# Routed experts' scatter as two fp32r products, with the expert's output rows split into a high and a low part

### What is the reference?

```python
def swiglu(x, w_gate, w_up, w_down):
    return (jax.nn.silu(x @ w_gate) * (x @ w_up)) @ w_down

def moe_swiglu(x, router, w_gate, w_up, w_down):
    logits = (x @ router).astype(jnp.float32)
    top_logits, top_idx = lax.top_k(logits, TOP_K_EXPERTS)
    top_w = jax.nn.softmax(top_logits, axis=-1)
    gates = jnp.sum(jax.nn.one_hot(top_idx, N_EXPERTS, dtype=jnp.float32) * top_w[..., None], axis=-2)
    gates = gates.astype(x.dtype)
    out = jnp.zeros_like(x)
    for e in range(N_EXPERTS):
        out = out + gates[..., e:e + 1] * swiglu(x, w_gate[e], w_up[e], w_down[e])
    return out
```

### What was edited?

The transposed 0/1 matrix and the expert's output rows become fp32r tiles. ScalarE writes the rounded rows `yhi`, VectorE subtracts them from PSUM to get `ylo`, and a new semaphore `kept_low`, raised after the two subtractions, replaces `kept` for TensorE. Each f32 scatter matmul becomes two fp32r matmuls, low part first, accumulated in the same bank.

```diff
-    pick, pickT, sg, hrow, y = scratch(K, st, [P, TT, CAP], [CAP, 2, T], [CAP, 2, 512], [CAP, 2, 512], [CAP, D])
+    pick, sg, hrow = scratch(K, st, [P, TT, CAP], [CAP, 2, 512], [CAP, 2, 512])
...
+    pickT, yhi, ylo = (new(n, *shape)[0:CAP] for n, shape in (
+        ("picked_rows", (2, T)), ("y_high", (D,)), ("y_low", (D,))))
...
         def scatter(e, half):
             if half == 0:
-                pe.wait_ge(S["kept"].h, e + 1)
+                pe.wait_ge(S["kept_low"].h, e + 1)
                 pe.wait_ge(S["split"].h, e + 2 if e < NE - 1 else e + 1)
             for m in (2 * half, 2 * half + 1):
                 if m == 3:
                     pe.wait_ge(S["added"].h, 4 * e + 1)
-                nc.tensor.matmul(K.ps[5 + m % 3][:, :], pickT[:, e % 2, m // 2 * P:(m // 2 + 1) * P],
-                                 y[:, m % 2 * 512:(m % 2 + 1) * 512], start=True, stop=True).then_inc(S["spread"].h, 1)
+                for part, ys in enumerate((ylo, yhi)):
+                    last = nc.tensor.matmul(K.ps[5 + m % 3][:, :], pickT[:, e % 2, m // 2 * P:(m // 2 + 1) * P],
+                                            ys[:, m % 2 * 512:(m % 2 + 1) * 512], start=(part == 0), stop=(part == 1))
+                last.then_inc(S["spread"].h, 1)
...
                     if s == 0 and e:
-                        pe.wait_ge(S["kept"].h, e)
+                        pe.wait_ge(S["kept_low"].h, e)
...
                 for h in range(2):
-                    last = nc.scalar.activation(y[:, h * 512:(h + 1) * 512], K.ps[2 + h][0:CAP, :], ACT.Copy)
+                    last = nc.scalar.activation(yhi[:, h * 512:(h + 1) * 512], K.ps[2 + h][0:CAP, :], ACT.Copy)
                 last.then_inc(S["kept"].h, 1)
...
+            if p == N - 1:
+                dve.wait_ge(S["kept"].h, e + 1)
+                for h in range(2):
+                    c = slice(h * 512, (h + 1) * 512)
+                    last = V.tensor_tensor(ylo[:, c], K.ps[2 + h][0:CAP, :], yhi[:, c], ALU.subtract)
+                last.then_inc(S["kept_low"].h, 1)
```

More of the change, by code:

```diff
@@ L71, in __init__ @@
             "picked", "gathered", "rounded", "split", "high", "done", "gated", "hidden", "flipped", "turned", "low",
-            "kept", "spread", "added")}
+            "kept", "kept_low", "spread", "added")}
         self.front = {n: Sig(sem(f"front_{n}")) for n in (
```

### What did one profiled run look like?

One profiled execution on the slowest core, in us unless ns is written; L12 is line 12 of the kernel. 1 busy time (PEld: TensorE's weight loads), 2 busy tenths in 40 slices (PEclk: granted clock), 3 DMA queues, 4 the chain that ended last, 5 costly groups with the idle time before them and its releaser, 6 DMA issues. The chain is left out here.

```text
span 3340.4 us, 38468 instructions
## 1 busy us (share of the span) xinstructions
PE 2973.3 (89%) x15372; PEld 2271.3 (68%) x15372; DVE 1865.6 (56%) x2265; ACT 1396.6 (42%) x1786; POOL 13.5 (0%) x13
## 2 busy tenths in 40 slices
PE   6999599795899999999999789999778998889797
PEld 4799498675667676676676544548667776757796
DVE  3555444334788887888888530205444554345675
ACT  3211244232666666676666411213133333343554
POOL 0000000000000000000000000000000000000000
PEclk9999799897899999999999888899679999999898
DMA  4300245331798898998899895120012222210352
GB/s 156 135 1 1 76 152 183 133 114 66 297 350 331 339 350 320 348 347 329 340 352 344 321 420 197 57 76 4 1 51 84 88 89 76 88 45 20 122 188 76
DMA packets 95036, 589.98 MB, mean 177 GB/s; under 512 B 20464, under 2 KB 21488, under 8 KB 25488
## 3 DMA queue, kind: packets, MB, share of 16 engines
q1 hardware_dynamic: 91840, 581.22, 46.4%
q10 hardware_dynamic: 3024, 6.33, 0.5%
HBM read 586.46 MB, written 1.05 MB: 176 GB/s over the span
## 5 line engine op out<-in xcount | busy, mean ns | idle before, releaser
L1807 DVE TENSOR_TENSOR s_w_low<-weight_ring,s_w_high 128x2048 fp32r<-128x2048 f32 x336 | 759.6, 2289 | 136.9 <-ACT s_w_high L1746 133.0
L1746 ACT ACTIVATE s_w_high<-weight_ring 128x2048 fp32r<-128x2048 f32 x336 | 629.7, 1908 | 139.1 <-PE bank L1727 116.5
L248 DVE TENSOR_TENSOR s_w_low<-weight_ring,s_w_high 128x1024 fp32r<-128x1024 f32 x238 | 289.3, 1221 | 200.0 <-ACT s_w_high L233 199.9
L1727 PE MATMUL bank<-s_w_high,s_x_low 128*96 128x512 f32 x896 | 364.1, 406 | 7.6 <-DVE s_w_low L1807 7.6
L233 ACT ACTIVATE s_w_high<-weight_ring 128x1024 fp32r<-128x1024 f32 x238 | 249.6, 1052 | 282.8 <-PE bank L490 282.8
L490 PE MATMUL bank<-s_x_high,s_w_low 128*128 128x256 f32 (+1 forms) x1056 | 341.1, 323 | 29.4 <-DVE s_w_low L248 29.4
L1727 PE MATMUL bank<-s_w_high,s_x_high 128*96 128x512 f32 x896 | 359.1, 401 | 0.0
L1727 PE MATMUL bank<-s_w_low,s_x_high 128*96 128x512 f32 x896 | 357.3, 399 | 0.0
L490 PE MATMUL bank<-s_x_low,s_w_high 128*128 128x256 f32 (+1 forms) x1056 | 339.5, 321 | 0.0
L490 PE MATMUL bank<-s_x_high,s_w_high 128*128 128x256 f32 (+1 forms) x1056 | 339.2, 321 | 0.0
L344 PE MATMUL bank<-s_w_high,s_x_low 128*128 128x512 f32 x544 | 220.2, 405 | 56.8 <-DVE s_w_low L248 56.8
(11 more groups left out here) (437 smaller groups left out, 4297.6 us busy)
## 6 DMA issues: line engine op xcount, KB each, us to landing
weight_ring<-moe_w SPq DMA_DIRECT2D x336, 1024.0 KB, 6.3
weight_ring<-ada_w SPq DMA_DIRECT2D x48, 1024.0 KB, 12.8
weight_ring<-ffn_up SPq DMA_DIRECT2D x44, 1024.0 KB, 4.8
weight_ring<-ffn_w_in SPq DMA_DIRECT2D x22, 1024.0 KB, 4.8
weight_ring<-ffn_down SPq DMA_DIRECT2D x22, 1024.0 KB, 4.8
weight_ring<-ffn_w_down SPq DMA_DIRECT2D x11, 1024.0 KB, 4.8
weight_ring<-w_rkv_cols SPq DMA_DIRECT2D x8, 1024.0 KB, 8.2
weight_ring<-moba_qk SPq DMA_DIRECT2D x8, 1024.0 KB, 4.8
```

The costliest lines, as they stand in the source:

```text
L248: K.nc.vector.tensor_tensor(self.lo[:, b, :], self.source(c, i), self.hi[:, b, :], ALU.subtract)\
L1727: last = nc.tensor.matmul(o, xs[:, e % 2, k, :], ws[:, b, c], start=(k == 0 and m == 0), stop=(k == KT - 1 and m == 2))
L1746: nc.scalar.activation(halves(whi, kind, n, i), raw(kind, n, i), ACT.Copy).then_inc(S["high"].h, 1)
L1807: V.tensor_tensor(halves(wlo, kind, n, i), raw(kind, n, i), halves(whi, kind, n, i), ALU.subtract)\
```

### What were the times without the change?

| | |
|---|---|
| time, median of 3 runs | 3338.43 us |
| profiled execution, its own time | 3342.58 us |
| span of that execution | 3340.4 us |
| PE busy (TensorE matmul) | 2973.3 us (89%) |
| DVE busy (VectorE) | 1865.6 us (56%) |
| ACT busy (ScalarE) | 1396.6 us (42%) |
| L1684, the four scatter matmuls of eight experts | 64 records, median 592 ns |
| first and last scatter record | 989.6 and 1887.7 us |

### What happened to the run time?

New time over old: 0.9964, so close to no change.

| | before | after |
|---|---|---|
| time, median of 18 runs each | 3341.38 us (3330.72 to 3347.58) | 3329.43 us (3313.97 to 3335.71) |
| ratio, with its 95% interval | | 0.9964 (0.9952 to 0.9976), 8 to 16 us less |
| profiled execution, its own time | 3342.58 us | 3316.07 us |
| its span | 3340.4 us | 3314.0 us |
| DVE busy | 1865.6 us | 1876.1 us |

A forecast was written before the change was run, and what follows sets the result against it. TensorE was taken to bound the experts' stage, busy 128.28 of 130 us per expert. Seven experts at 1.2 us save 8.4 us and the stage's end loses 0.9 us: -7.5 us, 3330.9 us, range 3325.5 to 3335.5 us.

The forecast's parts named there:

- the sign: Whole kernel: faster by over 0.2% at a chance of 0.62, within 0.2% at 0.34, slower by over 0.2% at 0.04.
- the sum: Whole kernel: 0.9 us lost behind the last expert less 8.4 us gained over seven experts, -7.5 us, giving 3330.9 us.
- An f32 matmul costs 0.86 us of a full engine, two fp32r matmuls 0.46 us: TensorE's scatter in the experts' stage: each of an expert's four scatter matmuls gets 0.40 us shorter.
- Of an expert's four scatter matmuls three count, 1.2 us per expert: Behind weight pair 1 0.80 us counts, behind pair 2 only the last matmul's 0.40 us; 8.4 us over seven experts.
- VectorE's two added subtractions fit into its idle time: Behind ScalarE's copy: 1.34 us of subtractions fit into VectorE's 1.93 us idle; TensorE needs the following split 5 us later.
- The rival: At seven boundaries TensorE waits for subtractions and ScalarE's copy, 17 us more, 3348 us; slower by over 0.2% had chance 0.04.
- At the end of the stage 0.9 us is lost: Behind the last expert: subtractions add 1.34 us before the first matmul, which gets 0.40 us shorter; about 0.9 us lost.

### Why was the prediction right, and which term it lacked?

The forecast was 3330.9 us in a range of 3325.5 to 3335.5 us, 7.5 us less than before; measured were 3329.43 us against 3341.38 us, 12.0 us less (8 to 16). The time is in the range and the sign is right, but the gain is larger than the sum had it. That the time came out closer (1.5 us off) than the gain (4.5 us off) is luck: the sum started from 3338.43 us, a median of three runs, which was 3 us low. The main cause of the gain is the one forecast: TensorE has no slack in the experts' stage, and the scatter now takes it less time. It gives about 8 us. About 5 us more come from the clock, and the prediction did not have them.

**An f32 matmul costs 0.86 us of a full engine, two fp32r matmuls 0.46 us.** Right. Two f32 scatter matmuls took 1.73 us from start to start, four fp32r ones 0.92 us. The Trainium skill ("FP8 and Floating Point Precision", section "TensorE Precision Notes") says that true fp32 makes four passes through the array; 0.86 us against 0.23 us for one fp32r matmul of the same width is 3.7 times, which is near that.

**Of an expert's four scatter matmuls three count, 1.2 us per expert.** Right. The fourth waits for VectorE's first add, so what the third gains was forecast only to lengthen that wait. An expert took 128.25 us with f32 and 127.06 us with fp32r where the clock did not fall, 1.19 us less. From start to start the wait cost TensorE 1.98 us before and 2.41 us after. With the fourth matmul moved away from that wait the f32 kernel went from 3340.80 to 3315.05 us and the fp32r kernel from 3329.5 to 3309.61 us.

**VectorE's two added subtractions fit into its idle time.** Right. They take 1.29 us, VectorE's idle time ahead of the next split shrank from 1.93 to 0.52 us, and the kernel before with the subtractions alone took 3343.32 us, a ratio of 1.0012 (0.9992 to 1.0032). Its fourth matmul still waited 1.72 us, and TensorE stood idle ahead of no expert's first scatter matmul but the last one's. The rival, that they hold TensorE up at every expert (17 us more), is ruled out by that.

**At the end of the stage 0.9 us is lost.** Too much. The subtractions cost 1.31 us there, but from the last expert's first scatter matmul to the first matmul behind the stage it took 4.1 us after and 5.1 us before. That is 1.0 us back where 0.40 had been counted, so the loss is 0.3 us. The forecast counted one of the four matmuls that stand there one behind the other; the start of their last record moved from 3.11 to 1.92 us behind the first.

**The sum, -7.5 us, had no term for the clock.** This is the step that failed. TensorE's clock was taken as the same before and after. But behind the 1.72 us wait the granted clock fell to 0.50 (1.2 GHz) at all seven boundaries between experts in the trace of before, and each fall cost 1.57 us. The row of one expert's length that the sum was made from has a mean clock of 0.99, and that missing 1% of 130 us is the fall. In two traces of the kernel after there were two and three falls. The two traces of kernels with the f32 scatter, its wait and its full work (the kernel before, without and with the subtractions) have seven and five, so 3.5 fewer in the mean, and 3.5 x 1.57 = 5.5 us; with 7 x 1.19 - 0.3 = 8.0 us it makes 13.5 us, inside the measured 8 to 16 us. How many falls each timed run had is not known, only those of the traces, so the 5.5 us are an estimate.

Why they are fewer is shown by two kernels that change nothing near the wait. The fp32r kernel with five more matmuls per expert, so that its waits lie as far apart as the f32 kernel's, fell at all seven boundaries and took 3344.09 us, about 15 us more than without them, of which the matmuls are 8 x 5 x 0.23 = 9.2 us. The f32 kernel with five matmuls fewer fell at two and took 3321.55 us, 17 us less than the f32 kernel's 3338.61 us on that chip, where the matmuls are 9.2 us. So neither fp32r nor the length of the wait (2.14 us after, 1.72 us before) brought the clock back, but the shorter distance from one wait to the next. In the trace of before the falls begin 129.71 us apart and the waits end 129.81 us apart, so the clock falls 1.71 us behind the first wait and 1.08 us behind the last: the clock goes by a rhythm that is not the kernel's. The Trainium skill ("TensorE: Matmul & The Clock Gate", section "What's actually happening") says that the gate looks at TensorE's activity in a rhythm of its own, which a kernel's start does not reset, so that runs of one kernel differ. The traces agree: two of the same kernel had two and three falls.

### What carries over to other kernels?

Price a cut in a full engine by start-to-start distances, and follow each piece up to the next wait: a piece in front of a wait that another chain ends is worth nothing. Look for short waits of TensorE in a stage where it is otherwise full, and read the granted clock in the few microseconds behind them, as a mean of 0.99 over the stage hides them. Removing such a wait was worth far more here (26 us with the f32 scatter, 20 us with the fp32r one) than the cheaper matmuls (8 us). Part of a gain or loss can come from the waits falling in or out of step with the clock's own rhythm, and that part can turn with any small change of the period.

### What did the runs show of the hardware that was not expected?

- A wait of 1.72 us in a stream of matmuls without any other gap was enough to halve the granted clock: it fell 0.65 to 1.71 us after the first matmul behind a wait of 1.72 or 2.14 us and cost 1.57 us each time.
- The same wait brought a fall at 7, 5 or 2 of 7 boundaries with f32 and at 7, 3 or 2 with fp32r. At 127.1 us from wait to wait no two boundaries in a row had one; at 129.8 us, once they began, all did. Where the wait was gone, no boundary had one.
- Around the scatter of the last expert the clock fell in four of five traces in which TensorE waits 2.5 us ahead of it, and in none of three in which it waits 1.2 us. With f32 matmuls at 0.50 it took 6.80 us there, against 3.70 us at 1.00.
- Of the program's last 1,300 us, the same work took between 1305.7 and 1317.7 us in eight traces, which is as much as the whole effect of the change.
